# Own keys, values and queries from rounded products, with the norm weights moved into the projection weights

**Trace summary.** How to read it: one execution, slowest core, us unless ns; L and a number is a source line. 1 busy time by engine, 2 the same in 40 slices (tenths; PEclk the granted TensorE clock), 3 DMA queues, 4 the chain that set the end, 5 groups by cost and what they waited for, 6 DMA issues and landing times.

```text
span 445.0 us, 7387 instructions; the slowest of 8 cores (440.8 to 445.1 us)
## 1 busy us (share of the span) xinstructions
PE 416.4 (94%) x2864; PEld 372.6 (84%) x2864; DVE 293.7 (66%) x430; ACT 253.5 (57%) x424; POOL 173.3 (39%) x153
## 2 busy tenths in 40 slices
PE   1988999788999999998998999999999999999994
PEld 1457999677777777765897999999999999999993
DVE  3658799576875788658799655555555555555542
ACT  2458767535878878799747544444444444444441
POOL 0037886474568669457642211121121121112101
PEclk9999999969999999999999999999999999999996
DMA  7779999549100000001446455555555555552002
GB/s 184 252 218 305 331 320 281 174 115 306 55 1 1 0 1 1 0 1 48 144 136 196 130 201 186 180 176 178 192 183 186 190 190 189 176 175 77 1 1 94
DMA packets 21074, 64.27 MB, mean 144 GB/s; under 512 B 3088, under 2 KB 3984, under 8 KB 20144
## 3 DMA queue, kind: packets, MB, share of 16 engines
q1 hardware_dynamic: 21040, 63.81, 45.3%
HBM read 62.75 MB, written 1.05 MB: 143 GB/s over the span
## 4 chain that ended last, share of the span: by engine, by line
PE 73%; DVE 9%; DMA 5%; ACT 5%; issue 4%; POOL 2%; SPq 0%; ACTq 0%; DVEq 0%; POOLq 0%
PE ps L70 16%; PE ps L72 16%; PE ps L71 16%; PE ps L663 3%; PE ps L768 3%; PE ps L781 3%; PE ps L769 3%; PE ps L783 3%; PE ps L782 3%; PE ps L742 3%; DMA ws_raw<-in_x_rest 2%; ACT rounded L65 2%; DMA q_raw<-in_w_kv 2%; DMA qu_raw<-in_w_qu 1%; ACT x_tok L988 1%
## 5 line engine op out<-in xcount | busy, mean ns | idle before, releaser
L627 POOL TENSOR_TENSOR silu<-silu,rs 128x256 f32<-128x256 f32 x22 | 31.3, 1421 | 152.9 <-ACT silu L1182 152.9
L337 POOL TENSOR_TENSOR p_lo<-probs,p_hi 128x512 fp32r<-128x512 f32 x32 | 43.0, 1348 | 34.3 <-ACT p_hi L65 33.7
L1024 ACT ACTIVATE probs<-ps 128x512 f32<-128x512 f32 (+1 forms) x68 | 40.8, 600 | 20.9 <-PE ps L769 20.1
L65 ACT ACTIVATE rounded<-ws_raw 128x1024 fp32r<-128x1024 f32 x33 | 34.7, 1055 | 30.3 <-PE ps L72 26.5
L65 ACT ACTIVATE p_hi<-probs 128x512 fp32r<-128x512 f32 (+1 forms) x68 | 42.4, 628 | 0.0
L337 DVE TENSOR_TENSOR p_lo<-probs,p_hi 128x512 fp32r<-128x512 f32 (+1 forms) x36 | 29.3, 819 | 19.1 <-ACT p_hi L65 19.0
L65 ACT ACTIVATE k_st<-ws_raw 128x1024 fp32r<-128x1024 f32 x19 | 20.1, 1057 | 24.7 <-PE ps L72 24.7
L65 ACT ACTIVATE v_lo<-ws_raw 128x1024 fp32r<-128x1024 f32 x18 | 19.0, 1056 | 23.5 <-PE ps L72 23.5
L1389 DVE TENSOR_TENSOR k_st<-ws_raw,k_st 128x1024 fp32r<-128x1024 f32 x19 | 23.2, 1224 | 13.3 <-ACT k_st L65 13.3
L70 PE MATMUL ps<-wkv_hi,rounded 128*128 128x256 f32 x112 | 32.0, 286 | 0.0
L1389 DVE TENSOR_TENSOR rounded<-ws_raw,rounded 128x1024 fp32r<-128x1024 f32 x18 | 23.1, 1286 | 13.2 <-ACT rounded L65 13.2
(11 more groups left out here) (263 smaller groups left out, 1502.5 us busy)
## 6 DMA issues: line engine op xcount, KB each, us to landing
ws_raw<-in_w_stream SPq DMA_DIRECT2D x74, 512.0 KB, 3.4
x_tok<-in_x_tok SPq DMA_DIRECT2D x16, 512.0 KB, 8.2
ws_raw<-in_x_rest SPq DMA_DIRECT2D x7, 1024.0 KB, 9.8
qu_raw<-in_w_qu SPq DMA_DIRECT2D x16, 256.0 KB, 6.4
x_own<-in_x_own SPq DMA_DIRECT2D x4, 288.0 KB, 8.7
q_raw<-in_w_kv SPq DMA_DIRECT2D x2, 512.0 KB, 8.2
out_x<-y_out SPq DMA_DIRECT2D x3, 256.0 KB, 2.4
rope<-in_rope SPq DMA_DIRECT2D x1, 512.0 KB, 11.3
```

The lines of the kernel that those rows point to most:

```text
L65: return act.activation(hi, src, ACT.Copy, scale=scale)
L337: subtract(p_lo[0:r, n % RING, :], probs[0:r, n % P_RING, :], p_hi[0:r, n % RING, :].bitcast(F32), ALU.subtract).then_inc(pool_lo_done if ...
L627: pool.tensor_tensor(silu[:, f % 2, :], silu[:, f % 2, :], rs2[:], ALU.mult).then_inc(scaled_done, 1)
L1024: act.activation(probs[0:r, n % P_RING, :], ps[0:r, 4 + (g + kt) % 2, :], ACT.Exp, scale=SCALE).then_inc(exp_done, 1)
```

**Timings so far.**

| | before |
|---|---|
| median of the runs | 447.61 us (447.41 to 447.84) |
| the profiled execution's own time | 447.32 us |
| its span, slowest core (all cores) | 445.0 us (440.8 to 445.1) |
| PE busy | 416.4 us, 94% |
| DVE busy | 293.7 us, 66% |
| ACT busy | 253.5 us, 57% |
| POOL busy | 173.3 us, 39% |

**Computes.**

```python
def rmsnorm(x, g):
    y = x * lax.rsqrt(jnp.mean(x * x, axis=-1, keepdims=True) + EPS)
    return y * g

h = rmsnorm(h_res, norm_mix[l])          # h_res: 16 meta tokens + 2048 tokens, width 1024
proj = h @ w_in[l]                       # queries 512 | keys 128 | values 128 | pooling input u 512
q = apply_axial_rope(rmsnorm(q, q_norm[l]), cos, sin)
k = apply_axial_rope(rmsnorm(k, k_norm[l]), cos, sin)
attn = rmsnorm(gqa_bidirectional(q, k, v), attn_out_norm[l])      # 8 heads, 2 key heads, softmax over all 2064
pool = rmsnorm(multiscale_pool(u, w_pool[l]), pool_scale[l])      # window means 2/4/8/16 minus the token, linear map
h_res = h_res + jnp.concatenate([attn, pool], axis=-1) @ w_out[l]
gu = rmsnorm(h_res, norm_ffn[l]) @ w_ffn_in[l]
h_res = h_res + (jax.nn.silu(gu[..., :D_FF]) * gu[..., D_FF:]) @ w_ffn_down[l]
return rmsnorm(h_res, norm_final)[:, N_META:]
```

**Patch.** The norm weights g_in are multiplied into the weights while these are rounded, and no more into x. w_kv comes in one load and is split hi and lo by rows of 128; own keys and values are three matmuls on halves each. Query weights get eight raw buffers of their own, loaded without waits, and four rooms for their halves. Loads, small constants (now issued by ACT), squares, splits and transposes stand in another order. The pooling weights' subtractions are shared: three of eight on POOL as a multiplication and a subtraction, five on DVE. `split_hi` and `matmul3` are unchanged.

```diff
-    X_RING, X_PAIRS, T_RING, QU_RING, U_RING = ROUNDED, 4, 3, 4, 4
+    X_RING, X_PAIRS, T_RING, QU_RING, U_RING, WQ_RING = ROUNDED, 4, 3, 4, 4, 4
     TURN_RING = 3
+    U_ON_POOL = (1, 3, 5)
...
-        wq_hi = [m.rounded[:, 2 + k, 0:DA] for k in range(2)]
-        wq_lo = [m.rounded[:, 2 + k, DA:2 * DA] for k in range(2)]
+        wq_rooms = [m.rounded[:, 2 + k, :] for k in range(2)] + [x_lo[:, 2 + k].rearrange("p k n -> p (k n)") for k in range(2)]
+        wq_hi, wq_lo = [room[:, 0:DA] for room in wq_rooms], [room[:, DA:2 * DA] for room in wq_rooms]
+        wq_raw = [qu_raw[:, k] for k in range(QU_RING)] + [m.w_raw[:, 6 + k, h * DA:(h + 1) * DA] for k in range(2) for h in range(2)]
...
+        def wait_u(eng, k):
+            if k in U_ON_POOL:
+                eng.wait_ge(u_lo_pool, U_ON_POOL.index(k) + 1)
+            else:
+                eng.wait_ge(u_lo_done, k + 1 - sum(c < k for c in U_ON_POOL))
...
-            def load_qu(w):
-                if w >= 3 * QU_RING:
-                    sp.wait_ge(u_lo_done, w - 3 * QU_RING + 1)
-                elif w >= KT:
+            def load_wq(k):
+                sp.dma_start(wq_raw[k], a["w_qu"][k]).then_inc(wq_in[k], 16)
+
+            def load_u(k):
+                if k >= QU_RING:
+                    wait_u(sp, k - QU_RING)
+                else:
                     sp.wait_ge(q_post, CT)
-                elif w >= QU_RING:
-                    sp.wait_ge(wq_lo_done, w - QU_RING + 1)
-                sp.dma_start(qu_raw[:, w % QU_RING, :], a["w_qu"][w]).then_inc(qu_in[w % QU_RING], 16)
+                sp.dma_start(qu_raw[:, k % QU_RING, :], a["w_qu"][KT + k]).then_inc(qu_in[k % QU_RING], 16)
 
             def load_own(i):
...
+                elif c == X_PAIRS - 1:
+                    sp.wait_ge(wq_lo_done, KT)
...
-            sp.dma_start(g_in[:], a["norm_mix"]).then_inc(g_in_in, 16)
             load_own(0)
-            load_wkv(0)
-            load_own(1)
-            load_wkv(1)
-            load_own(2)
-            load_own(3)
-            for w in range(QU_RING):
-                load_qu(w)
-            sp.dma_start(ident[:], a["ident"]).then_inc(const_in, 16)
-            for i, g in enumerate(("q_norm", "k_norm")):
-                sp.dma_start(g_qk[:, i, :], a[g].unsqueeze(0).broadcast_to([P, HD])).then_inc(const_in, 16)
+            sp.dma_start(wkv_raw[:], a["w_kv"]).then_inc(wkv_in, 16)
+            for i in range(1, OWN_PARTS):
+                load_own(i)
             load_rope(0)
+            for k in range(4):
+                load_wq(k)
+            load_wq(4)
             load_x(0)
-            load_qu(4)
+            load_wq(5)
             load_tokens(0)
-            load_qu(5)
+            load_wq(6)
+            load_wq(7)
             load_tokens(1)
-            load_qu(6)
             load_tokens(2)
-            load_qu(7)
             load_x(1)
...
-            for c in range(4, REST):
+            for c in range(4, REST - 1):
                 load_x(c)
                 load_tokens(2 * c + 1)
                 load_tokens(2 * c + 2)
-            for n in range(2 * REST + 1, NKT):
+            load_x(REST - 1)
+            for k in range(QU_RING):
+                load_u(k)
+            for n in range(2 * REST - 1, NKT):
                 load_tokens(n)
-            for w in range(KT, 2 * KT):
-                load_qu(w)
+            for k in range(QU_RING, KT):
+                load_u(k)
...
             def split_u(k):
-                w = KT + k
+                raw = qu_raw[:, k % QU_RING, :]
                 pool.wait_ge(u_hi_done, k + 1)
-                pool.tensor_tensor(wu_lo[k % U_RING], qu_raw[:, w % QU_RING, :], wu_hi[k % U_RING].bitcast(F32),
-                                   ALU.subtract).then_inc(u_lo_done, 1)
+                pool.tensor_scalar(raw, raw, g_in[:, k:k + 1], None, ALU.mult).then_inc(u_scaled, 1)
+                pool.wait_ge(u_scaled, U_ON_POOL.index(k) + 1)
+                pool.tensor_tensor(wu_lo[k % U_RING], raw, wu_hi[k % U_RING].bitcast(F32), ALU.subtract).then_inc(u_lo_pool, 1)
...
             for i in range(FIRST, PAIRS):
+                if i == PAIRS - 1:
+                    split_u(1)
+                if i + 2 < PAIRS:
+                    split_x(tiles(i + 2)[1])
+                key_add(i)
+                key_scale(i)
                 if i == 3:
                     pool.wait_ge(rope_in[2], 16)
                     gains(1, CT + 9, CT + NKT)
-                key_add(i)
-                if i + 2 < PAIRS:
-                    split_x(tiles(i + 2)[1])
-                key_scale(i)
-                if i == PAIRS - 2:
-                    split_u(0)
                 if i + 1 < PAIRS:
                     fill(i + 1)
-            split_u(1)
-            for k in range(2, KT):
+            for k in U_ON_POOL[1:]:
                 split_u(k)
...
             def queries(k):
                 pe.wait_ge(wq_lo_done, k + 1)
-                pe.wait_ge(xo_lo_done, k + 1)
                 for j in range(CT):
                     t = slice(j * P, (j + 1) * P)
-                    last = matmul3(pe, ps[:, j, :], xo_hi[:, k, t], xo_lo[:, k, t], wq_hi[k % 2], wq_lo[k % 2], k == 0, k == KT - 1)
+                    last = matmul3(pe, ps[:, j, :], xo_hi[:, k, t], xo_lo[:, k, t], wq_hi[k % WQ_RING], wq_lo[k % WQ_RING], k == 0, k == KT - 1)
                 last.then_inc(q_used, 1)
...
             def own_keys_values(k):
-                pe.wait_ge(wkv_scaled, k + 1)
+                pe.wait_ge(wkv_lo_done, k + 1)
                 if k % PART == 0:
-                    pe.wait_ge(own_in[k // PART], 16)
+                    pe.wait_ge(xo_lo_done, k // PART + 1)
+                halves = lambda w: w.rearrange("p (s n) -> p s n", s=2)
                 for i, j in ((0, 0), (0, 1), (1, 0)):
                     c0 = columns(tiles(i)[j]).start
-                    last = pe.matmul(kv_room(i, j), m.x_own[:, k, c0:c0 + tokens_of(i)], wkv_raw[:, k, :].rearrange("p (s n) -> p s n", s=2),
-                                     start=k == 0 and j == 0, stop=k == KT - 1 and j == len(tiles(i)) - 1)
+                    c = slice(c0, c0 + tokens_of(i))
+                    last = matmul3(pe, kv_room(i, j), xo_hi[:, k, c], xo_lo[:, k, c], halves(wkv_hi[:, k, :]), halves(wkv_lo[:, k, :]),
+                                   k == 0 and j == 0, k == KT - 1 and j == len(tiles(i)) - 1)
...
             for i in range(FIRST, PAIRS):
                 keys_values(i, 0)
-                turn_keys(i - 2)
-                if i == FIRST:
+                if i > FIRST:
+                    turn_keys(i - 2)
+                if i == FIRST + 1:
                     norms()
                 if i == PAIRS - 2:
                     turn_q(0, 0)
                 keys_values(i, 1)
+                if i == FIRST:
+                    turn_keys(0)
...
-            def split_own(k):
-                if k % PART == 0:
-                    act.wait_ge(own_in[k // PART], 16)
-                split_hi(act, xo_hi[:, k, :], m.x_own[:, k, :], g_in[:, k:k + 1]).then_inc(xo_hi_done, 1)
-
-            def split_kv(h):
-                act.wait_ge(wkv_scaled, (h + 1) * KT // 2)
-                split_hi(act, half_of(wkv_hi, h), half_of(wkv_raw, h)).then_inc(wkv_hi_done, 1)
+            def split_own(i):
+                act.wait_ge(own_in[i], 16)
+                split_hi(act, part(xo_hi, i), part(m.x_own, i)).then_inc(xo_hi_done, 1)
+
+            def split_kv(k):
+                if k == 0:
+                    act.wait_ge(wkv_in, 16)
+                split_hi(act, wkv_hi[:, k, :], wkv_raw[:, k, :], g_in[:, k:k + 1]).then_inc(wkv_hi_done, 1)
 
             def split_q(k):
+                act.wait_ge(wq_in[k], 16)
+                if k >= WQ_RING:
+                    act.wait_ge(q_used, k - WQ_RING + 1)
+                split_hi(act, wq_hi[k % WQ_RING], wq_raw[k], g_in[:, k:k + 1]).then_inc(wq_hi_done, 1)
+
+            def split_u(k):
                 act.wait_ge(qu_in[k % QU_RING], 16 * (k // QU_RING + 1))
-                if k >= 2:
-                    act.wait_ge(q_used, k - 1)
-                split_hi(act, wq_hi[k % 2], qu_raw[:, k % QU_RING, :]).then_inc(wq_hi_done, 1)
-
-            def split_u(k):
-                w = KT + k
-                act.wait_ge(qu_in[w % QU_RING], 16 * (w // QU_RING + 1))
                 if k < U_RING:
                     act.wait_ge(kv_done, NKT - CT if k < CT else NKT)
                 else:
                     act.wait_ge(u_used, k - U_RING + 1)
-                split_hi(act, wu_hi[k % U_RING], qu_raw[:, w % QU_RING, :]).then_inc(u_hi_done, 1)
+                split_hi(act, wu_hi[k % U_RING], qu_raw[:, k % QU_RING, :], g_in[:, k:k + 1]).then_inc(u_hi_done, 1)
...
+            act.dma_start(g_in[:], a["norm_mix"]).then_inc(g_in_in, 16)
+            act.dma_start(ident[:], a["ident"]).then_inc(const_in, 16)
+            for i, g in enumerate(("q_norm", "k_norm")):
```

(185 more changed lines are left out.)

**After the run.** New time over old: 1.0112, so slower.

| | before | after |
|---|---|---|
| median of the runs | 447.63 us | 452.94 us (452.24 to 453.92) |
| ratio | | 1.0112, 95% interval 1.0086 to 1.0138 |
| span of the slowest core (all cores) | 445.1 (440.8 to 445.1) | 450.6 us (444.1 to 450.6) |
| own keys and values start | 9.8 | 10.8 |
| queries start | 24.3 | 21.5 |

The change made the kernel 1.1% slower. The stage rows are medians over the eight cores of the profiled execution, from the starts of the first and last matmul of each kind.

The account below looks back on a forecast made before the run. The prediction saw gains only ahead of attention (110.4 us), with PE busy for 44.77 of 45.34 us in the key stage. Its terms, -5 + 2 - 2.5 + 2 - 3 + 1 = -5.5 us, gave 442.1 us, range 437.5 to 446.3.

Parts of the forecast that it names:

- Own keys and values in three passes, 5 us off, 2 us later: Own keys and values: 72 rounded matmuls save 5 us; waiting for all of w_kv, a rounding and a subtraction costs 2.
- Queries, 2.5 us off: Query stage, 14.26 us before: four rooms and weight loads without waits save about 2.5 us.
- The key stage gives back 2 us: Key stage: starting some 5.5 us earlier with loads only partly issued earlier, it gives back about 2 us.
- Behind the key stage, 3 us off and 1 us on: Behind key stage: earlier last squares and first query-input weights save about 3 us; DVE's five of eight subtractions cost 1.
- The strongest way to the other side, 449 us: Ahead of attention: earlier start only meets x and token transfers, DVE's added subtractions delay maxima; 449 us, slower given 0.07.
- three stretches: The parts ahead of attention that change: own keys and values with queries, key stage, and what follows it; together -5.5 us.

**Why the prediction was wrong.**

It forecast 442.1 us (437.5 to 446.3), a gain of 5.5; measured were 452.9 us, a loss of 5.3 by the medians and of 5.0 by the ratio 1.0112. The main cause of the loss is the new order of the work inside the rounds of the key stage and in its tail, on VectorE (DVE), GpSimd (POOL), ScalarE (ACT) and the load queue (SP). The rounds are the passes of the key stage, two token tiles each; the tail is the last loads, squares and weight splits around its end. With both put back, the new order of TensorE (PE) kept and the rest of the change left in, the kernel ran at 0.9959 of the time before, against 1.0112 with them, which is 6.8 us. The largest single part that was isolated is a collision of DVE and GpSimd in the key stage: starting one GpSimd job (scaling the last rope rows) a round earlier gave back 3.8 us alone. These two figures overlap and aren't to be added.

**Own keys and values in three passes, 5 us off, 2 us later.** Right in net, 2.8 us against 3 forecast, with both terms smaller than forecast: the stage went from 14.8 to 10.8 us (medians of the cores), and it started 1.0 us later, not 2.

**Queries, 2.5 us off.** Right: 14.3 to 11.2 us, with no idle time left. Together the key stage started 5.7 us earlier (32.9 in place of 38.6), forecast 5.5.

**The key stage gives back 2 us.** This is the step that failed. It gave back 7.2 us (44.9 to 52.1), more than the front had gained. I read the share of DMA and of DVE there as the limit and put a small charge on it, but never laid the new order of DVE against that of GpSimd. In the changed order both do their next two-input subtraction first in a round, and GpSimd's rope products, put behind its split of x, fall beside DVE's query products. These took 4.33 us, and the next subtraction 3.28. With GpSimd's rope job a round earlier they took 2.12 and 1.20, and the key stage fell to 48.1 us. In the kernel before, the query products already met GpSimd (3.44 us), but the stage had no PE wait over 0.6 us. With keys and further work queued behind the late subtraction, PE waited 3.6 us on all eight cores and then ran at half clock for 3.4 to 6.1 us, which costs some 1.7 to 3 us more. The rest is one or two waits of 0.6 to 1.8 us on every core. The transfers were not the reason: with the token loads cut to an eighth, the stage still took 50.3 us and the wait stayed at 3.2 to 3.6 us. Neither fix brings the stage back to 44.9 us: even with rounds and tail in their old order it took 47.3, and of these 2.4 us some 1.3 are waits of PE; the cause of the rest stays open.

**Behind the key stage, 3 us off and 1 us on.** Wrong in sign as well. From the last key matmul to attention it took 30.0 us and not 25.1. I took the squares of the last tiles to come earlier because they stand earlier in ACT's order. But they wait for token tiles that are now loaded behind four weight tiles, and these in turn wait 2.1 us for buffers that the second query tile still holds. ACT stands in its order until the tokens land, with the rounding of the first queries behind them. PE waited 1.9 to 4.0 us for that on six cores. With short token loads the stretch was 27.3 us. Putting loads, squares and splits of the tail back alone was worth only 1.2 us (ratio 1.0086, not clear of noise), since PE then waits up to 3.3 us for the last values, which hang on the same tokens. With the rounds put back alone (TensorE's order among them), the kernel was no faster (454.2 us, ratio 1.0132): the second query tile was then finished later, the four weight tiles waited for it (8.3 us in the load queue), and PE waited 6.2 to 7.1 us for the first queries. So rounds and tail hang together, and their parts can't be added.

**The strongest way to the other side, 449 us.** It named the earlier start running into the transfers, and DVE's subtractions delaying the maxima. The time did go that way, but for another reason in the key stage, as above. Behind it the transfers have their part, and so have the maxima: the waits of PE for them rose from 0.7 us in all to 2.8 (medians of the cores). With the shared subtractions kept and the tail in its old order they were 1.3, so most of the rise belongs to the order of the tail, not to the sharing. Even in the best variant, attention started 29.3 us behind the last key matmul and not 25.1, with a wait of up to 3.3 us for the last values and 6.8 to 10.3 us at half clock in place of 3.4 to 6.8. Its key stage started 5.4 us earlier, and the whole gained 1.8 us. The trace shows where the rest went, 2.4 us in the key stage and 4.2 behind it. That is more than the 5.4, for its profiled execution shows no gain. How much of the 4.2 is late tokens, half clock or dearer splits is not settled. And the front by itself is not shown to gain anything: with TensorE's old order beside it the ratio was 1.0017 (0.9996 to 1.0038), so 2.6 us hang on TensorE's new order, in which PE no longer waits 2.2 us for GpSimd early in the stage.

**The chances.** 0.88 for faster rested on a sum of three stretches of which only the first was measured in the form in which it would run; the other two were orders of work on four engines, and 2 us and 1 us were small charges for moving them.

**What to carry to other kernels.**

Before trusting a reorder, lay the new queues of VectorE and GpSimd side by side. Here two-operand work on SBUF that met there ran one after the other, and some 4 us by which VectorE was delayed (2.2 in its products, 2.1 in the subtraction) became 3.6 us of idle TensorE plus its clock. A job moved ahead in an in-order engine's list comes earlier only if its data does; otherwise it holds back all that stands behind it, here the rounding of the queries behind squares of tokens still under way. A load queue is such a list too: a load that waits for a buffer holds back all loads behind it. And time the parts apart, but expect them to hang together: put back singly, the rounds gave back nothing and the tail 1.2 us; put back together, with TensorE's new order kept, they gave back 6.8.

**What the hardware showed that I had not expected.**

- GpSimd's two-input operation held up DVE's for nearly all of the 2.2 us in which both ran: a 1.2 us subtraction took 3.28 us, ending 1.08 us behind GpSimd's.
- A PE wait of 3.6 us brought the granted clock to its lower level (1.2 GHz, 0.50 in the windows) for 3.4 to 6.1 us behind it on all eight cores, and key matmuls started every 0.21 us and not every 0.12. Waits of 0.6 to 1.8 us in the same stage left the clock at 1.00. The length of the wait doesn't decide it alone: with the tail put back, one of the eight cores waited the same 3.6 us at the same place and kept 1.00 throughout.
- A full-precision product of 128x256 took two rows and 14.8 / 24 = 0.62 us; three rounded matmuls took 10.8 / 24 = 0.45 us per product in the same place, and 0.36 us at the pace of the key stage. Both stages include slower first matmuls: of the full-precision rows 8 took the first 3.65 us and later ones 4 us per 16.
